# Up-projection of a feed-forward layer as seven block products instead of eight, with the weight sums on GpSimd

## The diff under test

With gate and value as the two column blocks of the weights (B11, B12 for the first half of the inner dimension, B21, B22 for the second), and the two token halves and two halves of the inner dimension as the blocks of the activations, a group's 2 x 2 by 2 x 2 block product is done as seven products of 24 matmuls, 168 in all (the Winograd form of Strassen). The seven activation variants `vH`, `vL` are made once, ahead of group 0 and along with it. In each group four weight differences are made in place by GpSimd (`t1 = B12 - B11`, `t3 = B22 - B12`, `t2 = B22 - t1`, `t4 = B21 - t2`); each can begin only when `wlo` of the operand that it overwrites has been made. Products are summed in three PSUM banks, of which there are two sets; ScalarE snapshots three partial sums and VectorE adds three of the result blocks from them. All 44 groups are done first; `f` goes to memory piece by piece, and the eleven down-projection rounds follow, with `f` read back four pieces at a time. Activations no longer stay in `hH`, `hL`; raw weights have eight buffers. The loops over the rounds are unrolled.

```diff
+GROUPS = FCH
+PRODUCTS = 7
+UP_END = GROUPS * PRODUCTS
+HI, LO, USED, RAWS = U_F0, U_F0 + 4, U_F0 + 2, U_F0 // RAW
...
+    vH = [place(f"vH{i}", [P, 8, HALF], F32R, off=H0 + 2 * i * VAR) for i in range(PRODUCTS)]
+    vL = [place(f"vL{i}", [P, 8, HALF], F32R, off=H0 + (2 * i + 1) * VAR) for i in range(PRODUCTS)]
+    vR = [place(f"vR{i}", [P, 8, HALF], F32, off=H0 + (2 * i + 1) * VAR) for i in range(PRODUCTS)]
...
+    ups = [place(f"up_raw{i}", [P, UNIT], off=EARLY + i * UNIT * 4) for i in range(2)] + \
+          [place(f"up_raw{i}", [P, UNIT], off=E0 + (i - 2) * UNIT * 4) for i in range(2, 4)] + [raw[:, i, :] for i in range(RAW)]
...
+    fbuf = [region(H0 + 2 * i * VAR, (f"fH{i}", [P, FPR, T], F32R), (f"fL{i}", [P, FPR, T], F32R))[0] for i in range(2)]
+    fR = [place(f"fR{i}", [P, FPR, T], F32, off=H0 + (2 * i + 1) * VAR) for i in range(2)]
...
-        def up(base, per, it, l0, rnd, pair):
-            for l in range(4):
-                slab(Unit(base, per, it, l0 + l), w_up, 8 * (l % 2), rnd * 512 + (pair * P + l // 2 * DFF))
-        def down(base, per, it, l0, rnd):
+        def up(g):
+            if g == 1:
+                sp.wait_ge(w_lo, U_F0 + 4)
+            if g >= 2:
+                sp.wait_ge(w_lo, LO + PRODUCTS * (g - 1))
+            for u, (k0, col) in enumerate(((0, 0), (0, DFF), (8, DFF), (8, 0))):
+                sp.wait_ge(w_raw[u], 16 * (RAWS + g))
+                sp.dma_start(ups[up_slot(g, u)].rearrange("p (k n) -> p k n", n=P),
+                             w_up[:, k0:k0 + 8, g * P + col:(g + 1) * P + col]).then_inc(w_raw[u], 16)
+        def store_f(g):
+            sp.wait_ge(f_done, g + 1)
+            sp.dma_start(d_f[g], ft[:, g % 2, :]).then_inc(f_st[g % 2], 16)
+        def down(j):
+            r, l = j // 8, j % 8
...
+            sp.wait_ge(w_raw[j % RAW], 16 * (RAWS + GROUPS + j // RAW))
+            sp.dma_start(ups[down_slot(j)].rearrange("p (k n) -> p k n", n=256), rows[r, :, :, l * 256:(l + 1) * 256]
+                         ).then_inc(w_raw[j % RAW], 16)
...
+        for g in range(GROUPS):
+            up(g)
+            if g >= 3:
+                store_f(g - 3)
...
+        def first_sums(g):
+            b11, b12, b22 = (ups[up_slot(g, u)] for u in range(3))
+            gp.wait_ge(w_raw[1], 16 * (RAWS + g + 1))
+            gp.wait_ge(w_lo, LO + PRODUCTS * g + 1)
+            gp.tensor_tensor(b11, b12, b11, ALU.subtract).then_inc(t1_done, 1)
+            gp.wait_ge(w_raw[2], 16 * (RAWS + g + 1))
+            gp.wait_ge(t1_done, g + 1)
+            gp.tensor_tensor(b12, b22, b12, ALU.subtract).then_inc(t3_done, 1)
+        def second_sum(g):
+            t1, b22 = ups[up_slot(g, 0)], ups[up_slot(g, 2)]
+            gp.wait_ge(w_lo, LO + PRODUCTS * g + 2)
+            gp.tensor_tensor(t1, b22, t1, ALU.subtract).then_inc(t2_done, 1)
...
+            gp.tensor_tensor(vR[4][:, o, :], quad(0, 0)[:, o, :], quad(1, 0)[:, o, :], ALU.subtract).then_inc(s3_done, 1)
...
+        for g in range(GROUPS):
+            b11, b12, b22, b21 = (ups[up_slot(g, u)] for u in range(4))
+            if g:
+                first_sums(g)
+                second_sum(g)
+            gp.wait_ge(w_lo, LO + PRODUCTS * g + 4)
+            gp.wait_ge(t2_done, g + 1)
+            gp.tensor_tensor(b21, b21, b11, ALU.subtract).then_inc(t4_done, 1)
...
+        def f_rows(rnd):
+            for i in range(2):
+                gp.wait_ge(f_st[i], 16 * (2 * rnd + 2))
+            gp.dma_start(fR[rnd % 2], d_f[4 * rnd:4 * rnd + 4].rearrange("k p t -> p k t")).then_inc(f_in[rnd % 2], 16)
...
+        def up_hi(g, i):
+            n = PRODUCTS * g + i
+            if i in (0, 3, 5):
+                act.wait_ge(w_raw[OPERAND[i]], 16 * (RAWS + g + 1))
+            else:
+                act.wait_ge({1: t1_done, 2: t2_done, 4: t3_done, 6: t4_done}[i], g + 1)
+            if n >= 4:
+                act.wait_ge(w_used, USED + n - 3)
+            nc.scalar.copy(whi[n % 4], ups[up_slot(g, OPERAND[i])]).then_inc(w_hi, 1)
...
+        def variant_hi(i):
+            for n, o in enumerate(HALVES):
+                if i in (0, 3, 6):
+                    src = quad(*((0, 0), (0, 1), (1, 1))[i // 3])
+                else:
+                    src = vR[i]
+                    if i == 4:
+                        act.wait_ge(s3_done, n + 1)
+                    else:
+                        act.wait_ge(s_done, {1: 0, 2: 2, 5: 4}[i] + n + 1)
+                if i in (2, 3, 4):
+                    act.wait_ge(x1_st, 16 * 5)
+                nc.scalar.copy(vH[i][:, o, :], src[:, o, :]).then_inc(a_hi, 1)
...
+        def snap(g, i):
+            bank, done = ((0, snap_a), (2, snap_p5), (0, snap_u2))[i]
+            if g >= 2:
+                act.wait_ge((out_c11, out_c22, out_c12)[i], g - 1)
+            act.wait_ge(w_used, USED + PRODUCTS * g + i + 1)
+            nc.scalar.copy(snaps[g % 2][i], SETS[g % 2][bank][:, 0:HALF]).then_inc(done, 1)
+        def taps(g):
+            act.wait_ge(tail_tr, g + 1)
+            act.wait_ge(cv_done, 2 * g + 2)
+            act.wait_ge(w_used, USED + PRODUCTS * (g + 1))
+            nc.scalar.copy(us[:, 0, HALF:T], SETS[g % 2][0][:, 0:HALF]).then_inc(out_c21, 1)
+            if g:
+                act.wait_ge(f_done, g)
+            act.wait_ge(out_c12, g + 1)
+            act.wait_ge(out_c22, g + 1)
+            nc.scalar.mul(cv[:, 1, :], us[:, 1, :], tap(2, 1, g)).then_inc(us_c, 1)
+            act.wait_ge(out_c11, g + 1)
+            act.wait_ge(out_c21, g + 1)
+            nc.scalar.mul(cv[:, 0, :], us[:, 0, :], tap(2, 0, g)).then_inc(us_c, 1)
...
-            if not late:
-                f_split(rnd4, p)
-        def f_split(rnd4, p):
-            act.wait_ge(f_done, rnd4 + 2)
-            nc.scalar.copy(fH[:, p, :], ft).then_inc(f_hi, 1)
...
+        def f_split(rnd):
+            act.wait_ge(f_in[rnd % 2], 16 * (rnd // 2 + 1))
+            nc.scalar.copy(fbuf[rnd % 2][0], fR[rnd % 2]).then_inc(f_hi, 1)
...
+        for g in range(GROUPS):
+            if g:
+                taps(g - 1)
+                up_hi(g, 3)
+                snap(g, 0)
+                up_hi(g, 4)
+                snap(g, 1)
+                gelu(g - 1)
+                up_hi(g, 5)
+                snap(g, 2)
+                up_hi(g, 6)
+            if g < GROUPS - 1:
+                for i in range(3):
+                    up_hi(g + 1, i)
...
+    SETS = [(X[:, 0, :], X[:, 1, :], Y[:, 0, :]), (Y[:, 1, :], BT, BS)]
+    OPERAND = (0, 0, 0, 3, 1, 2, 3)
+    HALVES = (slice(0, 4), slice(4, 8))
+    def quad(t, k):
+        return mixT[:, 8 * k:8 * k + 8, t * HALF:(t + 1) * HALF]
...
+        def up_lo(g, i):
+            n = PRODUCTS * g + i
+            dve.wait_ge(w_hi, HI + n + 1)
+            dve.tensor_tensor(wlo[n % 4], ups[up_slot(g, OPERAND[i])], whi[n % 4], ALU.subtract).then_inc(w_lo, 1)
...
+        def variant_lo(i):
+            for n, o in enumerate(HALVES):
+                dve.wait_ge(a_hi, 2 * i + n + 1)
+                src = quad(*((0, 0), (0, 1), (1, 1))[i // 3]) if i in (0, 3, 6) else vR[i]
+                dve.tensor_tensor(vL[i][:, o, :], src[:, o, :], vH[i][:, o, :], ALU.subtract).then_inc(a_lo, 1)
...
+        for k in range(KD):
+            dve.scalar_tensor_tensor(out=mixT[:, k, PR], in0=xR[:, k, PR], scalar=coef[:, k, 0:1], in1=rbn[:, PR],
+                                     op0=ALU.mult, op1=ALU.mult).then_inc(h2_pre, 1)
+        variant_lo(0)
+        dve.wait_ge(h2_in, KD)
+        dve.wait_ge(h2_pre, KD + 2)
+        dve.wait_ge(x1_tr, 4 * (NB + 1))
+        for o in HALVES:
+            dve.tensor_tensor(vR[1][:, o, :], quad(1, 0)[:, o, :], quad(1, 1)[:, o, :], ALU.add).then_inc(s_done, 1)
+        dve.wait_ge(s_done, 2)
+        dve.wait_ge(x1_st, 16 * 5)
+        for o in HALVES:
+            dve.tensor_tensor(vR[2][:, o, :], vR[1][:, o, :], quad(0, 0)[:, o, :], ALU.subtract).then_inc(s_done, 1)
+        variant_lo(1)
+        dve.wait_ge(s_done, 4)
+        for o in HALVES:
+            dve.tensor_tensor(vR[5][:, o, :], quad(0, 1)[:, o, :], vR[2][:, o, :], ALU.subtract).then_inc(s_done, 1)
+        up_lo(0, 2)
+        variant_lo(2)
...
+        def block(g, i):
+            s, t = SETS[g % 2], snaps[g % 2]
+            dve.wait_ge(w_used, USED + PRODUCTS * g + (4, 5, 6)[i])
+            dve.wait_ge((snap_a, snap_p5, snap_u2)[i], g + 1)
+            dst = (us[:, 0, 0:HALF], us[:, 1, HALF:T], us[:, 1, 0:HALF])[i]
+            bank = (s[1], s[0], s[2])[i]
+            dve.tensor_tensor(dst, t[i], bank[:, 0:HALF], ALU.add).then_inc((out_c11, out_c22, out_c12)[i], 1)
...
+        def down_lo(j):
+            n = UP_END + j
+            dve.wait_ge(w_hi, HI + n + 1)
+            dve.tensor_tensor(wlo[n % 4], ups[down_slot(j)], whi[n % 4], ALU.subtract).then_inc(w_lo, 1)
+        def f_lo_part(rnd):
+            dve.wait_ge(f_hi, rnd + 1)
+            dve.tensor_tensor(fbuf[rnd % 2][1], fR[rnd % 2], fbuf[rnd % 2][0], ALU.subtract).then_inc(f_lo, 1)
```

(219 more changed lines are left out.)

327 lines of the change are left out of this document (154 added, 173 removed).

## The program it belongs to

```python
D_MODEL, D_FF = 2048, 5632
h2 = rms_norm(x, norm_g[2]) * (1 + mod[:, 4]) + mod[:, 3]
up = h2 @ w_up                                   # 2048 x 11264: gate half and value half
uc = causal_dwconv(up_ext, ffn_conv_w)           # three taps along the tokens, up_ext has the two rows before
f = (jax.nn.gelu(uc[..., :D_FF], approximate=True) * uc[..., D_FF:]) @ w_down
new_ffn = up_ext[:, -(FFN_CONV_K - 1):]
x = x + mod[:, 5] * rms_norm(f, norm_g[3])
```

## Baseline

| | us |
|---|---|
| time, median of 3 runs (lowest, highest) | 3323.26 (3321.68, 3324.17) |
| span of the profiled execution | 3316.6 |
| TensorE matmul busy | 3176.4 (96%) |
| TensorE weight load busy | 3001.7 (91%) |
| VectorE busy | 1676.2 (51%) |
| ScalarE busy | 1053.2 (32%) |
| GpSimd busy | 106.7 (3%) |

### Its profile

How to read it: one execution, slowest core, us unless ns; L and a number is a source line. 1 busy time by engine, 2 the same in 40 slices (tenths; PEclk the granted TensorE clock), 3 DMA queues, 4 the chain that set the end, 5 groups by cost and what they waited for, 6 DMA issues and landing times.

```text
span 3316.6 us, 63018 instructions
## 1 busy us (share of the span) xinstructions
PE 3176.4 (96%) x25411; PEld 3001.7 (91%) x25411; DVE 1676.2 (51%) x2418; ACT 1053.2 (32%) x1474; POOL 106.7 (3%) x197
## 2 busy tenths in 40 slices
PE   5789998988999999999989999999999999999998
PEld 2489998977999999999979999999999999999997
DVE  4752244456666666664355444444444444444445
ACT  3632222223333333333244232322223222232223
POOL 1000001010000000000000000000000000000000
PEclk7799999999999999999989999999999999999999
DMA  7664323234555555555322333232333323333233
GB/s 242 221 208 125 112 83 109 73 117 128 172 167 166 159 165 169 158 168 160 89 90 77 91 91 102 85 96 85 96 91 91 96 85 101 91 87 93 88 93 127
DMA packets 521253, 401.92 MB, mean 121 GB/s; under 512 B 15446, under 2 KB 462106, under 8 KB 520244
## 3 DMA queue, kind: packets, MB, share of 16 engines
q1 hardware_dynamic: 509298, 356.77, 36.5%
q0 software_dynamic: 11792, 42.65, 3.7%
HBM read 383.66 MB, written 20.24 MB: 122 GB/s over the span
## 4 chain that ended last, share of the span: by engine, by line
PE 91%; DVE 4%; DMA 2%; issue 2%; ACT 1%; DVEq 0%; ACTq 0%; SPq 0%
PE X L1447 12%; PE X L1448 12%; PE X L1449 12%; PE Y L1447 11%; PE Y L1449 10%; PE Y L1448 10%; PE BA L1497 2%; PE BS L1447 2%; PE BO L1449 2%; PE BS L1448 2%; PE BS L1449 2%; DMA raw<-in_w_ada 2%; PE BO L1447 1%; PE BO L1448 1%; PE BA L1447 1%
## 5 line engine op out<-in xcount | busy, mean ns | idle before, releaser
L1447 PE MATMUL X<-hH,whi 128*128 128x260 f32 x3232 | 936.8, 290 | 15.9 <-DVE hL L1289 7.3
L844 DVE TENSOR_TENSOR wlo<-raw,whi 128x1024 fp32r<-128x1024 f32 x564 | 681.8, 1220 | 522.7 <-ACT whi L570 518.1
L1448 PE MATMUL X<-hL,whi 128*128 128x260 f32 x3232 | 921.1, 285 | 0.0
L1449 PE MATMUL X<-hH,wlo 128*128 128x260 f32 x3232 | 920.0, 285 | 0.0
L570 ACT CAST whi<-raw 128x1024 fp32r<-128x1024 f32 x564 | 578.3, 1047 | 855.0 <-PE X L1449 306.8
L1447 PE MATMUL Y<-hH,whi 128*128 128x260 f32 x2720 | 776.0, 285 | 0.0
L1449 PE MATMUL Y<-hH,wlo 128*128 128x260 f32 x2720 | 767.4, 282 | 0.0
L1448 PE MATMUL Y<-hL,whi 128*128 128x260 f32 x2720 | 767.3, 282 | 0.0
L1447 PEld LDWEIGHTS X<-hH,whi 128*128 128x128 f32 x3232 | 616.2, 191 | 50.7 <-issue 27.8
L1449 PEld LDWEIGHTS X<-hH,wlo 128*128 128x128 f32 x3232 | 617.6, 191 | 0.0
L1448 PEld LDWEIGHTS X<-hL,whi 128*128 128x128 f32 x3232 | 617.2, 191 | 0.0
(11 more groups left out here) (431 smaller groups left out, 4200.3 us busy)
## 6 DMA issues: line engine op xcount, KB each, us to landing
raw<-in_w_ada SPq DMA_DIRECT2D x192, 512.0 KB, 3.8
raw<-in_w_up SPq DMA_DIRECT2D x176, 512.0 KB, 4.2
raw<-in_w_in SPq DMA_DIRECT2D x164, 512.0 KB, 3.9
raw<-in_w_down SPq DMA_DIRECT2D x88, 512.0 KB, 3.6
raw<-in_w_o SPq DMA_DIRECT2D x32, 512.0 KB, 4.3
k_s<-in_cache_kv_w POOLq DMA_DIRECT2D x48, 128.0 KB, 3.7
d_x<-xT POOLq DMA_DIRECT2D x1, 4160.0 KB, 15.4
xR<-d_x POOLq DMA_DIRECT2D x1, 4160.0 KB, 14.8
```

The costliest lines, as they stand in the source:

```text
L844: dve.tensor_tensor(wlo[u.spl], raw[:, u.raw, :], whi[u.spl], ALU.subtract).then_inc(w_lo, 1)
L1447: pe.matmul(ps, h, xh, start=first, stop=False)
L1448: pe.matmul(ps, h, xl, start=False, stop=False)
L1449: return pe.matmul(ps, l, xh, start=False, stop=last)
```

## Timing with the edit

New time over old: 1.0088, so slower.

The changed kernel takes 3349.94 us (median; 3348.5 to 3350.46) against 3322.47 us for the kernel before beside it: ratio 1.0088, 95% interval 1.0074 to 1.0103. It is 27 us slower, though it does a twelfth fewer matmuls of the feed-forward part (1056 of 12672). 3360 us was forecast, in a range of 3215 to 3425.

A forecast was written before the change was run, and what follows sets the result against it. It took a cycle through GpSimd and VectorE, not TensorE, to bound the group at 24.4 us: 3323 + 50 (43 groups) − 13 (both ends) = 3360 us, range 3215 to 3425 us.

The forecast's parts named there:

- The way in which the group gets slower: Up-projection: three of four GpSimd subtractions share a cycle with VectorE; it exceeds TensorE's 20.32 us and sets the group.
- The length of a group: Up-projection cycle through GpSimd and VectorE: 24.4 us, 1.2 above before; 43 groups add 50 us.
- 3.4 us for a subtraction with its wait: Each GpSimd weight subtraction in the cycle: twice VectorE's 1.22 us, plus about one wlo more of waiting.
- all else in the cycle: Cycle besides the subtractions: six wlo, two convolutions, a whi, product, tails, block sum and handovers, about 14.2 us.
- one `wlo` in each of three turns: Wait added to each cycle subtraction, about one wlo (1.22 us), as both engines read two large tensors.
- the way to 3405 us: Turns also stretch the fourth subtraction and the convolutions: a microsecond more per group, about 3405 us; no separate chance given.
- The ends: First group and last down-projection: start about even, a wait of 4.3 us goes; −13 us taken for both.
- 2.3 us per variant: First group: a low part for each of seven input variants, set against the old first group's 7.3 us hold.
- The strongest way to the other side: Subtractions take 2.4 us and disturb nothing: cycle 21.4 us, 3232 us in all; nearly the same chance, faster 0.45.

## Afterwards

### Why the prediction was right, and where it was off

**The main cause.** The seven products do save: with the four weight subtractions on VectorE the kernel takes 3210.8 us, 0.9666 of before. Put on GpSimd they make it 1.0088 of before, because a GpSimd instruction that reads SBUF and a VectorE instruction with two SBUF inputs do not run side by side. Replacing the subtractions by fills that read nothing, at equal or greater length and with all waits kept, gave 20.93 instead of 23.73 us per group and 3223.8 instead of 3349.9 us. Copies in the same pieces, which do read, gave 24.59 us per group and 3391.8 us. The trace shows where it happens: per group one low-part subtraction (`wlo`) takes 2.50 instead of 1.22 us and a step on 8 columns 2.36 instead of 0.22 us, both in a cycle that TensorE has to wait for. Of these stretches, 1.28 and 2.14 us, about 1.0 and all of the second delay the cycle. In sum: without them a group goes from 23.2 to 20.9 us, a gain of 2.3; with them it loses 2.8 again, and 0.5 us over 43 groups are the 21.6 us by which the groups became slower. The start, which became 30.6 us longer, and the end, 20.6 us shorter, add the rest.

The Trainium skill (SBUF — State Buffer, "Who interferes with whom") says that a VectorE instruction with two SBUF inputs contends with a GpSimd instruction that reads SBUF and not with one that only writes it; all of these runs agree with it.

**The way in which the group gets slower was right.** It was said that three of the four subtractions stand in one cycle with VectorE's instructions, that they are stretched by waits for each other, and that the cycle, not TensorE, sets the group. That is what the trace shows. Put the snapshots of PSUM ahead in ScalarE's queue and the group stays at 23.78 us, although TensorE's largest waits were named after them.

**The length of a group was overdone, by the part of the cycle that is not GpSimd's.** 24.4 us were forecast, 23.73 measured: 21.6 us of loss over 43 groups, not 50. The forecast was three times 3.4 us for a subtraction with its wait, 10.2, and 14.2 for all else in the cycle. The trace has three subtractions of 2.39 us, 7.2, and waits of about 1.0 and 2.14, so 10.3 for the first term. The second is what is left, about 13.4: VectorE's instructions follow each other every 1.14 us for a length of 1.22, and two convolution steps with their 8-column halves take 1.7 us instead of 1.93 (without the stretch). The subtraction was estimated well (twice VectorE's 1.22). The Trainium skill (GPSIMD Engine Reference, "Elementwise — side-by-side cycle accounting") gives 4497 ns for an addition of 2048 columns; half of that, an estimate, is 2.25 us, and the trace's 2.39 is near it.

The form of the waits was wrong, though their sum was right: not one `wlo` in each of three turns, but one such wait, and the larger one from the fourth subtraction, which the sum had left out of the cycle. The forecast had named stretching by the fourth subtraction as the way to 3405 us, a microsecond more per group; it did come, with 2.14 us, while the waits in two of the three turns did not.

**The ends came out with the wrong sign.** −13 us had been taken for them; start and end make +10 (30.6 later, 20.6 regained). At the start only the waits of the old kernel were weighed against 2.3 us per variant. The trace of the changed kernel has VectorE busy there almost without a break, 1732 to 1776 us, with 11.4 us of sums and six of the seven low parts, 2.4 us each, between them; with only one variant formed the first `f` came 18.9 us earlier and the kernel took 3331.4 us. Here too the two engines held each other up. Each row below is two instructions of 1.23 us if nothing disturbs them; beside GpSimd's two for another variant one of each pair on VectorE takes 3.45 and 3.31 us, and the pair that comes after them 2.38 in all:

```profile
1749.00 4.61 DVE L1493 TENSOR_TENSOR vR<-merged 128x1040 f32<-128x1040 f32 x2 [1.13 <-ACT merged L882]
1753.65 4.46 DVE L1497 TENSOR_TENSOR vR<-vR,merged 128x1040 f32<-128x1040 f32 x2
1760.34 2.38 DVE L1501 TENSOR_TENSOR vR<-merged,vR 128x1040 f32<-128x1040 f32 x2
...
1749.04 6.81 POOL L595 TENSOR_TENSOR vR<-merged 128x1040 f32<-128x1040 f32 x2 [13.97 <-ACT merged L882]
```

So 4.3 of the 11.4 us of sums are stretch, and one of VectorE's 16 steps on 512 columns before them takes 3.47 instead of 0.74 us beside a weight subtraction that began at 1732.72. How much of this the first `f` pays was not tried. What makes the other 12 us of the start no run told apart: with fills the first `f` was 5 us earlier than in the changed kernel, with the subtractions on VectorE 2 us later. At the end, the last group's convolution now runs behind a down-projection that has begun, and a down-projection round takes 46.0 us where it took 46.9 among the up-projections (79 of its 88 units from 2868.2 to 3322.2 us, so 5.75 us for a unit), about 10 us over eleven rounds. That these two make the whole 20.6 us was read off the traces, not tried.

**The time itself was met in part by luck.** 3360 us were forecast, 3349.9 measured: the groups were taken 28 us too long and the ends 23 us too short, and the two errors cancel. The range, 3215 to 3425 us, held both outcomes, a kernel that is 3% faster as well as one that is slower, so that the time lies inside it says little.

**The strongest way to the other side** (subtractions that disturb nothing, 21.4 us per group, 3232 us) is what the run with fills measured: 20.93 us and 3223.8 us. It was priced well and given nearly even chances. What decided between it and the forecast was a single fact on the two engines that no row of before could show, since GpSimd issued only DMAs in the feed-forward part there.

### What to carry to other kernels

Before work is moved to GpSimd to relieve VectorE, list VectorE's instructions with two SBUF inputs and put both engines' times in one row: here 9.6 us of subtractions and about 13 us of such instructions are 22.7 us in a group that TensorE could do in 20.3. That is a warning, not a bound that this case proves: what counted was which of them met. The same subtractions on the busier VectorE, 90% busy, cost nothing that could be seen. And do not take the name beside TensorE's wait for the cause: follow the engine named until a cycle closes, then change the length of one member of it.

### What the runs showed of the hardware

A short instruction suffers as much as a long one: the convolution step on 8 columns, 0.22 us, took 2.36 us when it came just after a subtraction had begun. It goes the other way too. In group 0, VectorE issued one two-input instruction after another from 1767 to 1776 us, and the subtraction beside them took 11.35 us. In order of time, the same subtraction in group 0 and in group 1 of the changed kernel:

```profile
1767.39 11.35 POOL L615 TENSOR_TENSOR up_raw<-up_raw,up_raw 128x1024 f32<-128x1024 f32 x1 [7.63 <-DVE wlo L1455]
...
1799.02 2.84 POOL L615 TENSOR_TENSOR raw<-raw 128x1024 f32<-128x1024 f32 x1 [5.61 <-DVE wlo L1455]
```

With fills in the same place, beside the same row of VectorE instructions, the pieces kept their length (1.97 and 0.53 us). VectorE instructions with one input in SBUF and one in PSUM kept theirs too: the sums of snapshot and bank took 0.41 us where they overlapped a subtraction. GpSimd's prices here, for 128x1024 float32: fill 0.96 us, copy 1.08 us (half of the 2.15 us of two), subtraction 2.39 us, against 1.22 us for the subtraction on VectorE.
